# Stick-breaking attention: exp, ln and second exp of three different pieces in one ScalarE tick

### What is the reference?

```python
z = jnp.einsum('bqhd,bkhd->bhqk', qb, kb, preferred_element_type=jnp.float32) * scale
visible = s_idx < t_idx
log_beta = jax.nn.log_sigmoid(z)
log_keep = jnp.where(visible, jax.nn.log_sigmoid(-z), 0.0)
tail = lax.cumsum(log_keep, axis=3, reverse=True) - log_keep
a = jnp.where(visible, jnp.exp(log_beta + tail), 0.0)
outs.append(jnp.einsum('bhqk,bkhd->bqhd', a.astype(v.dtype), vb))
```

### What does the change do?

The ln moves one tick later. In a tick ScalarE issues the exp of piece t-1, the ln of piece t-2 and the second exp of piece t-3. GpSimd's mask of the softplus moves to the tick of piece t-2 with it. The exp gets a wait for the ln of three pieces earlier, which read the same `e_sb` buffer. The instructions themselves, their number, their sizes and the order on TensorE and VectorE are the same.

```diff
                 for s0, s1, s2, s3, s4 in sb_ticks():
                     if s1 is not None:
-                        idx = s1 % NP
-                        kb, c, lo, hi = PCS[idx]
+                        kb, c, lo, hi = PCS[s1 % NP]
                         n = hi - lo
                         p = is_full(act, (b, "z", s1))
-                        act.activation(out=e_sb[s1 % 3][:, 0:n], in_=p[:, 0:n], func=AF.Exp).then_inc(free[s1 % 2])
-                        is_taken(act, (b, "z", s1))
                         if s1 >= 3:
-                            is_full(act, (b, "c", s1 - 3))
-                            act.wait_ge(d_lks, (b * 8 + (s1 - 3) // NP) * NLKS + lks_no[(s1 - 3) % NP])
-                        act.activation(out=sp_sb[s1 % 3][:, 0:n], in_=e_sb[s1 % 3][:, 0:n], func=AF.Ln, bias=1.0).then_inc(d_sp)
+                            act.wait_ge(d_sp, b * NSB + s1 - 2)
+                        act.activation(out=e_sb[s1 % 3][:, 0:n], in_=p[:, 0:n], func=AF.Exp).then_inc(free[at[(b, "z", s1)][0]])
+                    if s2 is not None:
+                        kb, c, lo, hi = PCS[s2 % NP]
+                        n = hi - lo
+                        is_taken(act, (b, "z", s2))
+                        if s2 >= 3:
+                            is_full(act, (b, "c", s2 - 3))
+                            act.wait_ge(d_lks, (b * 8 + (s2 - 3) // NP) * NLKS + lks_no[(s2 - 3) % NP])
+                        act.activation(out=sp_sb[s2 % 3][:, 0:n], in_=e_sb[s2 % 3][:, 0:n], func=AF.Ln, bias=1.0).then_inc(d_sp)
                     if s3 is not None:
                         kb, c, lo, hi = PCS[s3 % NP]
                         n = hi - lo
...
-                    if s1 is not None and DIAG[s1 % NP]:
-                        pool.wait_ge(d_sp, b * NSB + s1 + 1)
-                        pool.tensor_tensor(out=sp_sb[s1 % 3][:, 0:128], in0=sp_sb[s1 % 3][:, 0:128], in1=mstrict, op=ALU.mult).then_inc(d_spm)
+                    if s2 is not None and DIAG[s2 % NP]:
+                        pool.wait_ge(d_sp, b * NSB + s2 + 1)
+                        pool.tensor_tensor(out=sp_sb[s2 % 3][:, 0:128], in0=sp_sb[s2 % 3][:, 0:128], in1=mstrict, op=ALU.mult).then_inc(d_spm)
```

### What did one profiled run look like?

How to read it: one execution, slowest core, us unless ns; L and a number is a source line. 1 busy time by engine, 2 the same in 40 slices (tenths; PEclk the granted TensorE clock), 3 DMA queues, 4 the chain that set the end, 5 groups by cost and what they waited for, 6 DMA issues and landing times.

```text
span 3546.7 us, 60119 instructions; the slowest of 8 cores (3528.3 to 3546.7 us)
## 1 busy us (share of the span) xinstructions
PE 2541.8 (72%) x15344; PEld 1220.3 (34%) x15344; DVE 1437.6 (41%) x3146; ACT 2033.9 (57%) x4420; POOL 866.6 (24%) x1477
## 2 busy tenths in 40 slices
PE   4876666657665888888848766666576659888887
PEld 2432222234332333333324332232343323333333
DVE  4432222230314566666544322222303145666665
ACT  3468888857563434434234688888575634434342
POOL 2012222222331322222220122222223313222221
PEclk9999999989897999999979999999898879999999
DMA  5100000000019856666451000000000198566663
GB/s 118 42 14 1 1 2 1 1 1 2 1 40 157 101 94 91 95 89 84 60 126 43 14 1 1 1 1 1 1 2 1 39 160 106 95 93 92 89 85 65
DMA packets 211381, 178.68 MB, mean 50 GB/s; under 512 B 6000, under 2 KB 187248, under 8 KB 211056
## 3 DMA queue, kind: packets, MB, share of 16 engines
q0 software_dynamic: 195072, 119.29, 26.5%
q1 hardware_dynamic: 15984, 55.53, 4.7%
HBM read 277.30 MB, written 16.78 MB: 83 GB/s over the span
## 4 chain that ended last, share of the span: by engine, by line
PE 37%; ACT 22%; issue 16%; DVE 12%; DMA 8%; POOL 3%; ACTq 1%; another core or an unknown queue 1%; DVEq 1%; POOLq 0%; SPq 0%
PE pb L628 9%; ACT arena L735 8%; DMA arena<-w_up 5%; PE pb L617 5%; ACT arena L723 4%; ACT arena L770 4%; PE pb L498 3%; DVE arena L1008 3%; DVE arena L1009 3%; PE pb L563 3%; PE pb L474 3%; PE pb L604 2%; ACT arena L805 2%; DVE arena L832 2%; PE pb L504 2%
## 5 line engine op out<-in xcount | busy, mean ns | idle before, releaser
L617 PE MATMUL pb<-arena 128*128 128x512 bf16 x2816 | 651.9, 388 | 137.2 <-DMA arena<-w_up 128.9
L832 DVE TENSOR_TENSOR arena<-arena 128x512 bf16<-128x512 bf16 (+6 forms) x972 | 303.7, 331 | 866.0 <-PE pb L505 437.0
L498 PE MATMUL pb<-arena,cbf_sb 128*128 128x512 bf16 (+3 forms) x640 | 224.3, 350 | 356.1 <-ACT arena L735 250.0
L617 PEld LDWEIGHTS pb<-arena 128*128 128x128 bf16 x2816 | 270.8, 99 | 516.1 <-issue 229.4
L728 ACT ACTIVATE arena<-arena 128x512 bf16<-128x512 f32 (+3 forms) x640 | 363.0, 567 | 132.8 <-ACT arena L723 114.6
L770 ACT ACTIVATE arena<-pb 128x512 bf16<-128x512 f32 (+3 forms) x640 | 317.8, 533 | 115.8 <-PE pb L577 64.3
L628 PE MATMUL pb<-arena 128*128 128x512 bf16 x1408 | 325.6, 395 | 54.8 <-POOL arena L1112 54.8
L805 ACT ACTIVATE arena<-pb,cw_sb 128x512 f32<-128x512 f32 x352 | 266.1, 774 | 163.2 <-PE pb L617 155.8
L723 ACT ACTIVATE arena<-pb 128x512 f32<-128x512 f32 (+3 forms) x640 | 337.1, 527 | 1.8 <-PE pb L491 1.5
L735 ACT ACTIVATE arena<-pb 128x512 bf16<-128x512 f32 (+3 forms) x640 | 330.2, 516 | 3.5 <-PE pb L505 3.3
L1106 POOL DMA_DIRECT2D arena<-w_up x176 | 164.6, 939 | 588.3 <-PE pb L617 582.9
(11 more groups left out here) (121 smaller groups left out, 3407.8 us busy)
## 6 DMA issues: line engine op xcount, KB each, us to landing
arena<-w_up POOLq DMA_DIRECT2D x176, 512.0 KB, 6.7
arena<-x SPq DMA_DIRECT2D x64, 512.0 KB, 4.9
out<-arena SPq DMA_DIRECT2D x32, 512.0 KB, 2.9
arena<-w_down POOLq DMA_DIRECT2D x22, 512.0 KB, 42.1
arena<-w_in POOLq DMA_DIRECT2D x16, 552.0 KB, 23.0
arena<-w_out POOLq DMA_DIRECT2D x16, 256.0 KB, 19.0
arena<-w_uq POOLq DMA_DIRECT2D x6, 192.0 KB, 4.1
arena<-g_mix SPq DMA_DIRECT2D x2, 512.0 KB, 5.4
```

The source lines that it names most:

```text
L498: pe.matmul(p[:, 0:n], lhsT=ntri, rhs=spt[:, 0:n], start=True, stop=False)
L617: ins = pe.matmul(p[:], lhsT=wup[gg % 3][:, kc, part * 128:(part + 1) * 128], rhs=h2T[:, kc, :], start=(kc == 0), stop=(kc == 7))
L832: return dve.tensor_tensor(out=out, in0=a, in1=b_, op=op)
```

### What were the times without the change?

| quantity | before |
|---|---|
| median time of 3 executions | 3545.55 us |
| time of the profiled execution | 3548.28 us |
| its span, slowest core (core 3) | 3546.7 us |
| spans of the 8 cores | 3528.3 to 3546.7 us |
| TensorE (PE) busy | 2541.8 us, 72% |
| ScalarE (ACT) busy | 2033.9 us, 57% |
| VectorE (DVE) busy | 1437.6 us, 41% |
| GpSimd (POOL) busy | 866.6 us, 24% |
| first exp, line 723, 640 times | 337.1 us busy, 1.8 us idle before |
| ln, line 728, 640 times | 363.0 us busy, 132.8 us idle before |
| second exp, line 735, 640 times | 330.2 us busy, 3.5 us idle before |
| 360 to 640 us (stick-breaking): ScalarE / TensorE busy | 244.3 / 181.9 of 280 us |

### Did it help?

Run time went down by 3.2%.

The changed kernel takes 3430.44 us (median of 4 executions, 3425.58 to 3432.12), against 3544.97 us for the kernel before on the same chip: a ratio of 0.9677, 95% interval 0.9658 to 0.9696. Ratios are of undisturbed executions of both; the medians of before include disturbed ones and so shift a little from comparison to comparison. The profiled execution's slowest core (core 3) went from a span of 3546.7 to 3430.6 us.

The account below looks back on a forecast made before the run. ScalarE was taken to set the pace of the stick-breaking loop, 1.81 us a tick. From 3545.6 us, 198 were taken away and 62 and 25 given back: 3435 us, range 3385 to 3505.

Parts of the forecast that it names:

- What bounds the loop, and what the change takes away: Stick-breaking loop: ScalarE sets the pace; separating the ln from the exp it reads saves 0.31 us a piece, 198 us.
- What the change gives back: Shorter path from ln to second exp: diagonal pieces stall, some 62 us, and narrow neighbours cost another 25 us.
- the forecast for the diagonal pieces: Second exps of 256 diagonal pieces: GpSimd's mask causes a stall near 0.5 us, at half price some 62 us.
- the forecast 1.88: Diagonal piece, ln to second exp: tail matmuls, mask and crossings take 1.88 us against a window of about 1.4 us.
- The forecast's other 25 us: Stick-breaking loop: narrow neighbouring pieces shorten the window of other pieces, giving back 25 us, an estimate.
- The way it could have missed: Every diagonal piece stalls 0.5 us (128 us); delayed tail matmuls cost ordinary pieces 0.1 us each; time near 3510 us.

### Why was the prediction right?

The forecast was 3435 us and the time is 3430.44. Its terms can each be checked.

**What bounds the loop, and what the change takes away: right.** The step was that ScalarE sets the pace with exp, ln and second exp in a row, and that the ln loses 0.31 us a piece because it directly follows the exp that it reads: 0.20 us idle and 0.10 us of lost overlap, 198 us over 640 pieces. This is the main cause of the gain, shown from both sides. With only the ln moved behind the second exp, in its old step of the loop, the idle time before the ln fell from 132.8 to 2.9 us and the kernel took 3372.9 us. With exp and ln put back in a row but kept in the later step, the gap was back at 131.8 us and the kernel took 3580.6 us, 0.7% more than before. The size was also right. In the order exp, second exp, ln, the two loops of one core take 876.1 us, of which 20.0 are idle time of other kinds: 856 us without waits. The kernel before takes 1050.7 us, or 1045 without its 5.3 us of other waits. That is 189 us, or 0.30 us a piece. About 0.21 of it was the visible gap; the rest never shows as idle, since two instructions that follow each other without a wait overlap by some 0.09 us and a waiting pair does not.

The Trainium skill says the same of the overlap: in "ScalarE: Activation LUTs", section "What ACT_TABLE_LOAD costs", back-to-back activations overlap by about 93 ns. The traces agree: an exp of 0.58 us is followed after 0.48. The Trainium skill, in its page "Perfetto Trace Analysis", section "DVE / Act Engine Instruction", places an instruction's reported end at the acknowledgement of its write and lets the semaphore become visible only after that. This case's trace agrees in that the dependent ln starts 0.20 us behind the reported end of the exp; which part of the handover takes the 0.20 us, no run here shows.

**What the change gives back: right in kind, 87 us forecast, 75 measured, and the sum is near partly by luck.** The step was that the path from the ln through mask and tail matmuls to the second exp no longer fits into one tick (one step of the loop) when the piece is diagonal. Leaving GpSimd's mask of the softplus out of the changed kernel shortened the loops by 59 us (936.3 to 877.1) and the kernel to 3373.7 us; the forecast for the diagonal pieces was 62 us. The 59 us are 44 us of idle time (64.7 to 20.8) and 15 us of overlap that a stalled pair of instructions loses: without their idle time the changed kernel's loops would still need 871.6 us, some 15 more than the 856 of the order that hardly waits. The forecast spread half of nearly 0.5 us over all 256 diagonal pieces. Measured, the 128 pieces that are 384 and 512 wide wait about 0.3 us each on average (20.9 and 18.8 us over 64 each) and lose the overlap on top, and those of width 128 and 256 hardly stall. In the tick that was read the path measured 1.70 us, not the forecast 1.88.

The luck is in TensorE's clock, for which the forecast had no term. In the changed kernel the granted clock was 0.50, the lower level (1.2 GHz), for a while near the start of 11 of the 16 heads of core 3, its slowest core, and the first eight pieces of such a head took about 1.5 us longer than those of the other five. Without the mask it fell in 4 heads. The seven falls fewer make some 10 of the 59 us, an estimate; no run held the clock, so this share is read from the trace and not shown by an experiment. The stalls at the full clock are then nearer to 50 us than to the forecast 62.

The forecast's other 25 us, for narrow neighbours that shorten the window of other pieces, was not tested by itself. Without the mask 20.8 us of idle time are left on core 3; 5.5 of them stand before the first exp of the sixth piece of a head, which is longest when the clock has fallen. How much narrow neighbours cause is open.

**The way it could have missed.** Delayed tail matmuls were to hold back the next score matmul and with it ordinary pieces, for a time near 3510 us. The idle time before the first exp, which waits for the scores, is only 11.1 us in the changed kernel, where it was 1.8 before, and 10.0 of it stand before the sixth piece of each head: mostly 0.84 us where the clock had fallen, 0.19 in the other heads. Ordinary pieces in the middle of a head lose nothing there.

**Net:** 189 us taken away; 59 us of other waits (5.3 to 64.7) and 15 us or so of overlap given back; 114 us measured in the loops of core 3, and 114.5 us between the medians.

### What carries over to other kernels?

When ScalarE sets the pace and runs two dependent instructions in a row, the cost is the visible gap plus the overlap that the pair loses: here 0.21 + 0.09 us a pair, 18% of the loops before. One independent instruction in between removed it; look for one in the same tick first. Moving the consumer to a later tick removed it too, but shortened the path behind it. Here the tightest pieces, those that pass through GpSimd, then waited, and with the overlap and clock lost around them two fifths of the gain were given back (75 of 189 us).

### What did the runs show of the hardware?

The recorded duration of a ScalarE instruction was longer where the engine waited less, though its pace did not fall. The 512-wide ln lasts 631 ns on average between 360 and 560 us in the kernel before, 645 in the changed one, 666 with the ln behind the second exp and 683 without the mask, yet the full tick is 1.47 us in the changed order and in that with the ln last. In the changed kernel the busy times of the three instructions add up to 1062 us, in loops that last 936.3 us. Such sums are no measure of the engine's work, and pace is better read from start to start.

TensorE's granted clock fell to 0.50 (1.2 GHz) for 3.4 us or more near the start of some heads. Ahead of one such fall in the changed kernel, at 401.3 us, TensorE had waited 0.48, 0.76 and 0.77 us for the mask of three narrow pieces in a row. A head with nearly the same waits kept the full clock, so what decides it is not shown. The kernel before had the fall in 8 of its 16 heads as well, and it cost next to nothing there: the first eight pieces took 11.8 us with it and 11.7 without.
